# Low parts of the first weights on GpSimd at each entrance of a two-stack transformer kernel, and a shared last scaling

### What is the reference?

```python
def first_block(x, ...):                     # mixers: nsa ("nsa"), dilated ("dil")
    for i in range(DEPTH):
        h, gate = adaln_norm(x, c, norm_g[i], ada_w[i], ada_b[i])
        y = nsa_mixer(h, ...) if i == 0 else dilated_mixer(h, ...)
        x = x + gate * y
    return rms_norm(x, final_g)

def second_block(x, ...):                    # mixers "ab", "cd"; then a feed-forward each
    for layer in range(DEPTH):
        mix = _mixer_ab(x, ...) if layer == 0 else _mixer_cd(x, ...)
        x = _layer_norm(DEEPNORM_ALPHA * x + mix, ln1_g[layer], ln1_b[layer])
        ffn = _swiglu(x, ffn_w_gate[layer], ffn_w_up[layer], ffn_w_down[layer])
        x = _layer_norm(DEEPNORM_ALPHA * x + ffn, ln2_g[layer], ln2_b[layer])
    return x
```

### What was edited?

Low parts of one half item move to GpSimd at `dil_in` and `ab_in` (item 1, half 0), a second one at `cd_in` (item 0, half 1), and the gate and up low parts of step 0 at both feed-forwards. GpSimd makes them between the two `rstd` of the entrance. VectorE makes the rest of item 1 in two quarters, the last of them behind GpSimd's part. TensorE waits for those parts on GpSimd's counter. One of two fillers goes at `cd_in`. At the end of the program the second half of tile 0 is scaled by ScalarE and shifted by GpSimd in place of VectorE's one instruction, and its store waits for that.

```diff
@@ stores, in SP's order (tile 0: both halves, tile 1: both halves)
-                for half, (sig, value) in enumerate(((norm["half"], norm_half(8) + 1 + t), (norm["ready"], norm_ready(8) - 1 + t))):
+                later = (norm["centered"], 4) if t == 0 else (norm["ready"], norm_ready(8) - 1)
+                for half, (sig, value) in enumerate(((norm["half"], norm_half(8) + 1 + t), later)):
@@ GpSimd
-            rstd_of(1)
+            def low_half(name, item, half, cols):
+
+                n, k = first[name] + item, (split0[name] + item) % 2
+                at = slice(half * cols // 2, (half + 1) * cols // 2)
+                pool.wait_ge(hi_done, part0[name] + (2 * item + half + 1 if name != "cd_in" else 2 * half + item + 1))
+                pool.tensor_tensor(wlo[k][:, at], ring[:, n % SLOTS, at], whi[k][:, at].bitcast(F32), ALU.subtract).then_inc(item_done, 1)
+
+            def low_gate_up(i):
+
+                half = KT * P
+                pool.wait_ge(ffn[i]["gu_hi"], 1)
+                pool.tensor_tensor(wlo[0][:, 0:half], ring[:, 0, 0:half], whi[0][:, 0:half].bitcast(F32), ALU.subtract).then_inc(item_done, 1)
+                pool.tensor_tensor(wlo[0][:, half:2 * half], ring[:, 0, half:2 * half], whi[0][:, half:2 * half].bitcast(F32),
+                                   ALU.subtract).then_inc(ffn[i]["gu_lo"], 1)
+
+            rstd_of(1, 0)
+            low_half("dil_in", 1, 0, DIL_K * DIL_W)
+            rstd_of(1, 1)
...
-            rstd_of(2)
+            rstd_of(2, 0)
+            low_half("ab_in", 1, 0, KT * AB_W)
+            rstd_of(2, 1)
...
-            rstd_of(5)
+            rstd_of(5, 0)
+            low_gate_up(0)
+            rstd_of(5, 1)
...
-            half_w = KT * CD_W // 2
-            pool.wait_ge(hi_done, part0["cd_in"] + 2)
-            pool.tensor_tensor(wlo[1][:, 0:half_w], ring[:, (first["cd_in"] + 1) % SLOTS, 0:half_w], whi[1][:, 0:half_w].bitcast(F32),
-                               ALU.subtract).then_inc(item_done, 1)
-            rstd_of(6)
+            low_half("cd_in", 1, 0, KT * CD_W)
+            rstd_of(6, 0)
+            low_half("cd_in", 0, 1, KT * CD_W)
+            rstd_of(6, 1)
...
-            rstd_of(7)
+            rstd_of(7, 0)
+            low_gate_up(1)
+            rstd_of(7, 1)
...
             rstd_of(8, 1)
+            pool.wait_ge(norm["centered"], 3)
+            pool.tensor_tensor(x[:, 0, 512:1024], x[:, 0, 512:1024], b_last[:, 512:1024], ALU.add).then_inc(norm["centered"], 1)
@@ TensorE (its other edits only turn waits on lo_done and gu_lo into waits on item_done)
             turn_pe(pe, "x1", norm_tiles(6), 0)
-            keep_busy(2, G[1])
+            keep_busy(1, G[1])
@@ ScalarE, at its end
             row_spread(1)
+            sc_e.wait_ge(norm["centered"], 2)
+            sc_e.wait_ge(norm["rstd"], 2 * 8 + 1)
+            sc_e.activation(x[:, 0, 512:1024], x[:, 0, 512:1024], ACT.Copy, scale=rstd[:, 0:1]).then_inc(norm["centered"], 1)
@@ VectorE
+            def low_behind_pool(name, cols):
+
+                n, k, w = first[name] + 1, (split0[name] + 1) % 2, cols // 4
+                dve.wait_ge(hi_done, part0[name] + 4)
+                for part in (2, 3):
+                    at = slice(part * w, (part + 1) * w)
+                    if part == 3:
+                        dve.wait_ge(item_done, in_split[name])
+                    TT(wlo[k][:, at], ring[:, n % SLOTS, at], whi[k][:, at].bitcast(F32), ALU.subtract).then_inc(lo_done, 1)
...
                     mean_of_last()
-                    dve.wait_ge(hi_done, part0["cd_in"] + 3)
-                    low_cd(0, 1)
                     turn_low(dve, "x1", 0)
+                    dve.wait_ge(hi_done, part0["cd_in"] + 4)
+                    dve.wait_ge(item_done, in_split["cd_in"] + 1)
+                    low_cd(1, 1, 2, (0,))
                     variance_of_last()
-                    dve.wait_ge(hi_done, part0["cd_in"] + 4)
-                    dve.wait_ge(item_done, cd_in_split)
-                    low_cd(1, 1, 2)
+                    low_cd(1, 1, 2, (1,))
                     center(1, 0)
                     center(1, 1)
                 else:
                     center(0, 0, norm["centered"])
                     mean_of_last()
-                    center(0, 1)
+                    center(0, 1, norm["centered"])
                     dve.wait_ge(norm["squared"], 2 * NT + 2 * i + 1)
                     center(1, 0)
-                    dve.wait_ge(norm["rstd"], 2 * n + 1)
-                    scale_half(n, b, 0, 1)
                     variance_of_last()
...
             def norm_1(t):
                 if t == 1:
-                    low("dil_in", 0, 1, DIL_K * DIL_W, (1,))
+                    low_behind_pool("dil_in", DIL_K * DIL_W)
...
             def dil_lows():
                 low("dil_in", 0, 0, DIL_K * DIL_W, (1,))
-                low("dil_in", 0, 1, DIL_K * DIL_W, (0,))
...
             def norm_2(t):
                 if t == 1:
-                    low("ab_in", 0, 1, KT * AB_W, (1,))
+                    low_behind_pool("ab_in", KT * AB_W)
...
             def ab_lows():
                 low("ab_in", 0, 0, KT * AB_W, (1,))
-                low("ab_in", 0, 1, KT * AB_W, (0,))
...
             def before_ffn(i):                     # both feed-forwards
-                        low_ffn(ffn[i], 0, 0, gu, "gu")
```

More of the change, by code:

```diff
@@ L405, in split_done @@
         def split_done(name, item):
-            return NSA_OUT_LOW + 2 * APART.index(name) + item + 1 + (1 if name == "cd_out" else 0)
-        cd_in_split = split_done("cd_out", 0) - 1
+            return NSA_OUT_LOW + 3 * APART.index(name) + item + 2 + (2 if name == "cd_out" else 0)
+        in_split = {"dil_in": split_done("dil_out", 0) - 1, "ab_in": split_done("ab_out", 0) - 1, "cd_in": split_done("cd_out", 0) - 2}
+        gate_split = (split_done("ab_out", 1) + 1, split_done("cd_out", 1) + 1)
         block = ctx.enter_context(nc.Block())
@@ L1350, in low_ready @@
                 def low_ready(j, half):
-                    if name == "cd_in" and (j, half) == (1, 0):
-                        pe.wait_ge(item_done, cd_in_split)
+                    if name in in_split and (j, half) == (1, 0):
+                        pe.wait_ge(item_done, in_split[name])
+                    elif name == "cd_in" and (j, half) == (0, 1):
+                        pe.wait_ge(item_done, in_split[name] + 1)
                     else:
@@ L1420, in first_gate_up @@
             def first_gate_up(name, st, t):
-                pe.wait_ge(st["gu_lo"], 1)
                 for part, bank in enumerate((S[0], TB[0])):
+                    if part == 0:
+                        pe.wait_ge(item_done, gate_split[int(name[1:])])
+                    else:
+                        pe.wait_ge(st["gu_lo"], 1)
                     dst = bank[:, t * 2 * P:(t + 1) * 2 * P].rearrange("p (h c) -> p h c", h=2)
@@ L1814, in dil_item @@
                 for k in range(DIL_K):
-                    if t == 0 and k % 2 == 0:
+                    if isinstance(m, int) and (m, t, k) == (1, 0, 0):
+                        pe.wait_ge(item_done, in_split["dil_in"])
+                    elif t == 0 and k % 2 == 0:
                         pe.wait_ge(lo_done, m * 2 + (part0["dil_in"] + 1 + k // 2))
@@ L2578, in ffn_dve @@
                 turn_low(dve, turn_name, 1)
+                dve.wait_ge(st["gu_lo"], 1)
                 low_ffn(st, 0, 0, dn, "dn")
@@ L2617, in ffn_dve, with low_cd @@
                 hidden(FF_STEPS // 2 - 1, 1)
-            def low_cd(j, half, parts=1):
+            def low_cd(j, half, parts=1, which=(0,)):
                 w = KT * CD_W // 2 // parts
-                for part in range(parts):
+                for part in which:
                     at = slice(half * KT * CD_W // 2 + part * w, half * KT * CD_W // 2 + (part + 1) * w)
-                    TT(wlo[j][:, at], ring[:, (first["cd_in"] + j) % SLOTS, at], whi[j][:, at].bitcast(F32), ALU.subtract).then_inc(lo_done, 1)
+                    TT(wlo[j][:, at], ring[:, (first["cd_in"] + j) % SLOTS, at], whi[j][:, at].bitcast(F32),
+                       ALU.subtract).then_inc(lo_done, 2 if (half, part) == (1, 1) else 1)
             def ffn_out(i, n, g, b):
@@ L3072, in _, with before_ffn @@
             g5, b5 = next_vec(), next_vec()
-            def before_ffn(i):
-                def between(half):
-                    if half == 0:
-                        low_ffn(ffn[i], 0, 0, gu, "gu")
-                return between
-            project_out(2, "ab_out", None, before_ffn(0), lambda t: layer_norm(5, g5, b5, 2, t), "f0", last=last)
+            def before_ffn(half):
+                pass
+            project_out(2, "ab_out", None, before_ffn, lambda t: layer_norm(5, g5, b5, 2, t), "f0", last=last)
             note(vec_used)
@@ L3125, in _ @@
             g7, b7 = next_vec(), next_vec()
-            project_out(3, "cd_out", None, before_ffn(1), lambda t: layer_norm(7, g7, b7, 2, t), "f1", last=last)
```

(1 more changed line is left out.)

### Where does the old version spend its time?

How to read it: one execution, slowest core, us unless ns; L and a number is a source line. 1 busy time by engine, 2 the same in 40 slices (tenths; PEclk the granted TensorE clock), 3 DMA queues, 4 the chain that set the end, 5 groups by cost and what they waited for, 6 DMA issues and landing times.

```text
span 978.4 us, 15120 instructions
## 1 busy us (share of the span) xinstructions
PE 948.9 (97%) x5588; PEld 792.4 (81%) x5588; DVE 647.8 (66%) x1184; ACT 474.4 (48%) x790; POOL 201.0 (21%) x188
## 2 busy tenths in 40 slices
PE   5999999999999999999999999999999999999996
PEld 2799666878886789878888888879997788888885
DVE  3657566975764775677767666676447776766665
ACT  1453577535445645583344444444458334444442
POOL 2015337203960401081000000010008100000001
PEclk9999999999999999999999999999999999999999
DMA  9864655434565247214475555535521446455441
GB/s 374 350 253 170 218 213 182 157 137 172 203 215 205 87 171 249 87 59 157 156 258 206 206 206 185 190 142 204 203 87 60 156 151 259 182 185 186 185 182 43
DMA packets 24103, 178.35 MB, mean 182 GB/s; under 512 B 3791, under 2 KB 4223, under 8 KB 7927
## 3 DMA queue, kind: packets, MB, share of 16 engines
q1 hardware_dynamic: 19840, 166.70, 46.1%
q0 software_dynamic: 2224, 8.94, 2.9%
q10 hardware_dynamic: 1991, 2.07, 0.8%
HBM read 176.65 MB, written 1.05 MB: 182 GB/s over the span
## 4 chain that ended last, share of the span: by engine, by line
PE 86%; DVE 8%; ACT 2%; DMA 2%; issue 1%; POOL 1%; SPq 0%; DVEq 0%; ACTq 0%; POOLq 0%
PE G L1323 12%; PE G L1325 12%; PE G L1324 12%; PE S L1443 8%; PE T L1443 8%; PE S L1442 4%; PE T L1442 3%; PE T L542 2%; PE G L1567 2%; PE G L1584 1%; PE G L1576 1%; PE T L637 1%; DVE wlo L2438 1%; DMA early<-in_ada_w 1%; PE G L455 1%
## 5 line engine op out<-in xcount | busy, mean ns | idle before, releaser
L2574 DVE TENSOR_TENSOR wlo<-ring,whi 128x2048 fp32r<-128x2048 f32 x88 | 154.4, 1759 | 88.4 <-ACT whi L2148 52.8
L1323 PE MATMUL G<-whi,hTh 128*128 128x308 f32 (+3 forms) x480 | 163.9, 341 | 0.5 <-DVE hTl L583 0.3
L1325 PE MATMUL G<-whi,hTl 128*128 128x308 f32 (+3 forms) x480 | 161.1, 336 | 0.0
L1324 PE MATMUL G<-wlo,hTh 128*128 128x308 f32 (+3 forms) x480 | 161.0, 335 | 0.0
L2438 DVE TENSOR_TENSOR wlo<-ring,whi 128x1024 fp32r<-128x1024 f32 (+3 forms) x66 | 105.4, 1636 | 65.2 <-ACT whi L1999 65.0
L1443 PE MATMUL S<-hT,whi 128*128 128x512 f32 x336 | 122.1, 397 | 0.0
L1443 PE MATMUL T<-hT,whi 128*128 128x512 f32 x336 | 120.6, 394 | 0.0
L1323 PEld LDWEIGHTS G<-whi,hTh 128*128 128x128 f32 x480 | 90.2, 188 | 11.4 <-DVE hTl L583 2.4
L2143 ACT CAST whi<-ring 128x2048 fp32r<-128x2048 f32 x44 | 83.9, 1907 | 26.5 <-PE S L1602 17.0
L1999 ACT CAST whi<-ring 128x1024 fp32r<-128x1024 f32 (+3 forms) x66 | 75.1, 1186 | 44.3 <-PE G L1325 30.1
L1324 PEld LDWEIGHTS G<-wlo,hTh 128*128 128x128 f32 x480 | 90.4, 188 | 5.7 <-issue 0.7
(11 more groups left out here) (429 smaller groups left out, 1876.3 us busy)
## 6 DMA issues: line engine op xcount, KB each, us to landing
ring<-in_ffn SPq DMA_DIRECT2D x44, 1536.0 KB, 6.5
ring<-in_dil_w_in SPq DMA_DIRECT2D x16, 1024.0 KB, 4.8
ring<-in_cd_w_in SPq DMA_DIRECT2D x10, 1232.0 KB, 5.4
ring<-in_ada_w SPq DMA_DIRECT2D x12, 1024.0 KB, 6.8
early<-in_ada_w SPq DMA_DIRECT2D x8, 1024.0 KB, 10.0
ring<-in_nsa_w_in SPq DMA_DIRECT2D x5, 1432.0 KB, 6.2
ring<-in_ab_w_in SPq DMA_DIRECT2D x4, 1440.0 KB, 6.9
vec<-in_vecs POOLq DMA_DIRECT2D x11, 512.0 KB, 5.4
```

Of the source, the lines that this page charges most:

```text
L1323: pe.matmul(out_, act_h, w_h, start=first_, stop=False)
L1324: pe.matmul(out_, act_h, w_l, start=False, stop=False)
L1325: return pe.matmul(out_, act_l, w_h, start=False, stop=last_)
L2574: TT(wlo[b][:, part], ring[:, b, part], whi[b][:, part].bitcast(F32), ALU.subtract).then_inc(st[what + "_lo"], 1)
```

### What were the times without the change?

| what | value |
|---|---|
| time, median of 3 runs | 979.78 us (979.6 to 980.25) |
| profiled execution, its own time | 980.55 us |
| profiled execution, span | 978.4 us |
| TensorE matmul busy | 948.9 us (97%) |
| VectorE busy | 647.8 us (66%) |
| ScalarE busy | 474.4 us (48%) |
| GpSimd busy | 201.0 us (21%) |
| chain that ended last, by engine | PE 86%, DVE 8%, ACT 2%, DMA 2%, POOL 1% |

### What was expected?

TensorE was taken as 97% busy, with VectorE holding the chain of waits only briefly at the entrances and the end. Gains 0.5 + 0 + 0.9 + 0 + 0.6 = 2.0 us gave 979.8 - 2.0 = 977.8, taken as 977.9 us (976.2 to 980.0).

### What happened to the run time?

The kernel needs nearly the same time, 0.39% more.

The changed kernel took 983.86 us (median of 6 runs, 982.89 to 986.15) against 979.94 us before (6 runs): 1.0039 times as long, 95% interval 1.0028 to 1.0050. It is slower by 3.9 us, where 977.9 us (976.2 to 980.0) was forecast.

The account below looks back on a forecast made before the run.

Parts of the forecast that it names:

- dil_in, forecast 0.5 us gained: Dilated entrance: 1.2 us of VectorE's subtraction goes to GpSimd, but VectorE's last quarter waits for it, so 0.5 us gained.
- ab_in, forecast nothing: At ab_in 1.6 us leaves VectorE, but TensorE has tile 0 work nearly as long; GpSimd's part arrives about when wanted: 0.
- cd_in, forecast 0.9 us gained: At cd_in the 1.44 us subtraction leaves the path before tile 0's low split; ScalarE's copy hides some: 0.9 us gained.
- The feed-forwards, forecast nothing: At the feed-forwards TensorE enters the residual product without idle, so 2.3 us less on VectorE gives nothing.
- The end, forecast 0.6 us gained: At the end the 1.12 us scaling leaves the chain; GpSimd's extra addition holds following stores back somewhat: 0.6 us gained.
- The other side: VectorE stretches GpSimd's subtractions; TensorE waits 1 us each at dil_in, ab_in, cd_in; last store later: 981.5 us; slower chance 0.10.

### Why was the prediction wrong?

Measured were 983.86 us where 977.9 us was forecast, in a range from 976.2 to 980.0: a loss of 3.9 us (ratio 1.0039, interval 1.0028 to 1.0050) in place of a gain of 2.0 us.

**The main cause.** GpSimd's subtractions read SBUF, and a VectorE operation with two SBUF inputs that comes while one of them runs does not go on; it waits until GpSimd's instruction has ended, which takes twice as long as VectorE's own (2.40 us against 1.22 us for 1024 columns). At the three mixer entrances that hits work that TensorE waits for: a subtraction at `dil_in` took 3.15 us instead of 1.2, the residual addition at `ab_in` 3.08 instead of 0.69, the pair of scalings at `cd_in` 3.72 instead of 1.54. These entrances grew by 0.82, 0.86 and 1.27 us. With the low parts of those three entrances put back as they were, and nothing else, the kernel took 980.35 us, beside 980.66 us for the kernel before on the same chip. With subtractions that nobody reads added to the kernel before it took 988.55 us, and with memsets of about the same length in their place, which read nothing, 980.54 us.

The Trainium skill states the rule, on the page "SBUF — State Buffer", section "SBUF: two separate sides": VectorE and GpSimd share a pair of ports as an exclusive lock for the whole instruction, and a VectorE operation takes part with two SBUF inputs, against a GpSimd operation that reads SBUF. These traces agree: of GpSimd's 2.79 us at `cd_in` 2.39 us were left when the scalings began, and they took 2.18 us longer; a memset lengthened nothing.

**The step that failed.** The prediction used the contention in one direction only. It took from two equal GpSimd rows, 1.30 and 2.16 us, that GpSimd is stretched while VectorE subtracts, and priced only GpSimd's lateness. Whoever comes second waits, and at all three mixer entrances a VectorE operation that TensorE's work hangs on came second. The trace of the kernel before showed it in two places:

```profile
229.06 2.36 DVE L2438 TENSOR_TENSOR wlo<-ring,whi 128x1024 fp32r<-128x1024 f32 x2 [3.39 <-ACT whi L1999]
...
245.12 4.44 DVE L2438 TENSOR_TENSOR wlo<-ring,whi 128x1024 fp32r<-128x1024 f32 x2 [1.42 <-ACT whi L1999]
...
971.51 1.26 POOL L1314 TENSOR_TENSOR x<-x,vec 128x512 f32<-128x512 f32 x1
```

Beside the very GpSimd rows of 1.30 and 2.16 us (at 244.93 and 246.31) two of VectorE's subtractions took 4.44 us; with GpSimd idle two took 2.36 us. And of three equal scalings at the end, the one at 972.20, beside GpSimd's addition, took 1.12 us and the other two 1.42 us together. The prediction put the 1.12 us down as work that could leave the chain.

**dil_in, forecast 0.5 us gained.** VectorE was to be freed of a subtraction of 1.2 us; it stood still for about 2 us in the other one, which it kept, TensorE waited 1.06 us for that one, and the entrance cost 0.82 us more.

**ab_in, forecast nothing.** The forecast had GpSimd's part come about when TensorE wants it, and it did (4.78 us, and TensorE waited 0.16 us for it). But beside it VectorE's residual addition stood still for 2.4 us, and with it the chain of tile 1: 0.86 us lost.

**cd_in, forecast 0.9 us gained.** The mechanism was right: without the subtraction in front of the low split TensorE can begin earlier. But GpSimd began just ahead of the scaling of tile 0, and held it. With GpSimd's start moved behind the scaling, and nothing else changed, the kernel took 981.30 us and this entrance was 0.91 us shorter than before, in place of 1.27 us longer.

**The feed-forwards, forecast nothing.** Right: at the first one 7.73 us from the residual product to the first gate product of tile 1 in both kernels, at the second one 5.53 and 5.54 us from the residual product to tile 1's transposes. VectorE's operations beside GpSimd there read PSUM or a single SBUF tensor, and are not held.

**The end, forecast 0.6 us gained.** The variance of tile 1 was ready about 0.7 us earlier after the statistics, but the last two scalings now run against GpSimd's new addition and take 2.25 us in place of 1.42 us. From the statistics to the end it is 0.10 us more.

**The other side.** The strongest way to a slower kernel named the right three entrances, but as GpSimd being stretched and TensorE waiting 1 us for it at each, 981.5 us in all; the opposite, VectorE being held, was in neither sum. What stays open is small: the stages of the profiled execution explain 3.05 us and one late weight transfer 0.5 us, while the medians differ by 3.9 us.

### What carries over to other kernels?

Before work with SBUF inputs goes from VectorE to GpSimd, list what VectorE does in the same microseconds: if it has two SBUF inputs and lies on the critical chain, it pays for what is left of GpSimd's instruction, and the move can cost more than VectorE's own time for it did. Place the GpSimd operation beside VectorE work that reads PSUM or has one SBUF input, with a wait if necessary; at `cd_in` one wait turned 1.27 us lost into 0.91 us gained. A wait at this port does not show as idle time: compare the durations of equal instructions, since a row that takes longer than its twins holds the wait inside.

### What was not expected of the hardware?

- The blocked instruction is shown as busy: VectorE's subtraction of 1024 columns took 3.15 us with no idle time in front, where 1.2 us is its own. So VectorE's busy time fell by only 1.7 us, although 8.8 us of its subtractions had moved (1.2, 1.6, 1.4 and twice 2.3 us).
- The order of arrival decides. At `ab_in` VectorE was first by 0.03 us, and GpSimd's row took 4.78 us; its 1232 columns alone took 2.83 us.
- Memsets of GpSimd, 1.27 to 1.61 us each, ran beside two-input operations of VectorE with neither slowed: VectorE's rows kept 2.35, 3.21 and 1.54 us, and by a memset of 3072 columns elsewhere, 2.66 us, the memsets alone are estimated at 1.22 to 1.56 us.
